# Moving row squares, one transpose and the gate activation in a staged layer kernel

## The diff under test

Item 2 (the rotated queries) is transposed in step 5, not 4, and the third piece of the bias strip is multiplied in step 4, not 5. In step 7 the high and low part of item 4 stand ahead of the squares of item 7, of the gates and of the value slices. The gates are copied out of PSUM with their row scale, and Silu is applied to them in SBUF in step 12; GpSimd waits for that. The squares of the dense keys move from VectorE to ScalarE. ScalarE loads three row tiles before the last two slices of stage 1 and squares five tiles, the last two of them loaded after the first three squares, ahead of the copies to `raw`; the other three are squared in steps 0 to 2, and VectorE finishes the row norms in step 3. Small constants are loaded ahead of the slices of steps 0 and 1, and VectorE prepares its tables before the copies to `raw`.

```diff
...
 ITEM_ORDER = (0, 6, 7, 1, 2, 3, 4, 5, 8, 9)
 SUM_STEP = (0, 1, 2, 4, 5, 6, 7, 8)
-STRIP_STEPS = {1: 0, 2: 1, 5: 2}
-ROW_BUFFERS = 3
-SQUARES = {0: (0,), 1: (1, 2), 2: (3,), 3: (4,), 4: (5,), 5: (6, 7)}
-STATS = {1: (0, 1), 4: (1, 4), 5: (4, MT + 1)}
+STRIP_STEPS = {1: 0, 2: 1, 4: 2}
+ITEM_STEPS = (2, 3, 5, 6, 7, 8, 9, 10, 13, 14)
+ROW_BUFFERS, EARLY_ROWS = 3, 5
+SQUARES = {0: 5, 1: 6, 2: 7}
+STATS_STEP = 3
 def hybrid_layer(nc, xT, x_rows, pT, ln_g, w_in, w_out, w_ple, w_pgate, rel_bias,
...
         x_root, rstd_ready = sem("x_root"), sem("rstd_ready")
         raw_act, raw_dve = sem("raw_act"), sem("raw_dve")
         item_sq, item_red, item_root, item_norm = sem("item_sq"), sem("item_red"), sem("item_root"), sem("item_norm")
-        kb_sum, kb_root, kb_norm = sem("kb_sum"), sem("kb_root"), sem("kb_norm")
+        kb_sq, kb_sum, kb_root, kb_norm = sem("kb_sq"), sem("kb_sum"), sem("kb_root"), sem("kb_norm")
+        gate_silu = sem("gate_silu")
         item_t, item_hi, item_lo = sem("item_t"), sem("item_hi"), sem("item_lo")
         kb_raw, vb_hi, vb_lo, gate_done = sem("kb_raw"), sem("vb_hi"), sem("vb_lo"), sem("gate_done")
         va_end_out, va_end_sum = sem("va_end_out"), sem("va_end_sum")
...
         def item_at(step):
-            return item_sum_at(step - 2) if step - 2 in SUM_STEP else {13: 8, 14: 9}.get(step)
+            return ITEM_STEPS.index(step) if step in ITEM_STEPS else None
         def by_act(slices):
             return [s for s in slices if not by_pool(s)]
...
                 if c0 == KA:
                     sp.dma_start(x_raw(k, 0, SEQ), xT[k * P:(k + 1) * P, :]).then_inc(x_in[k], 16)
                 load_slice(s)
-            for s in range(S_GATES, STEPS[1].stop):
-                load_slice(s)
             for dst, src, arrived in constants:
                 sp.dma_start(dst, src).then_inc(arrived, 16)
-            for s in range(STEPS[1].stop, S_OUT + 2):
+            for s in range(S_GATES, S_OUT + 2):
                 load_slice(s)
             sp.wait_ge(strip_add, 3)
             sp.dma_start(strip_t.ap(), strip_s[:, :]).then_inc(strip_out, 16)
...
                 gt = gates[:, y_cols(g)].rearrange("p (i d) -> p i d", d=HD)
                 gp.wait_ge(den_inv, g + 1)
-                gp.wait_ge(gate_done, 2)
+                gp.wait_ge(gate_silu, 1)
                 gp.tensor_tensor(gt, gt, rden[:, 4 * g:4 * g + 4].unsqueeze(2).broadcast_to([P, 4, HD]), ALU.mult)\
                     .then_inc(gate_div, 1)
...
             act.wait_ge(ones_set, 1)
-            act.activation(small[:, 36:37], ones, ACT.Copy)
+            act.activation(small[:, 36:37], ones, ACT.Sqrt)
             act.wait_ge(gain_in, 16)
...
                     act.wait_ge(x_in[k], 16)
                     act.activation(x_part(0, k, 0, SEQ), x_raw(k, 0, SEQ), ACT.Copy, scale=gT[:, k:k + 1])\
                         .then_inc(x_hi, 1)
+                if s == S_GATES - 2:
+                    for m in range(ROW_BUFFERS):
+                        load_rows(m)
                 hi_slice(s)
-            for step in range(2):
-                for s in by_act(STEPS[step]):
-                    hi_slice(s)
-            for m in range(ROW_BUFFERS):
-                load_rows(m)
-            for m in range(0, 8, 2):
+            def raw_out(m):
                 act.wait_ge(acc_ready, ACC1 + m + 1)
                 act.activation(raw[:, m, :], ps[:, m, :], ACT.Copy).then_inc(raw_act, 1)
+            gate0, gate1 = by_act(STEPS[1])
+            for m in range(ROW_BUFFERS):
+                square_rows(m)
+            for m in range(ROW_BUFFERS, 2 * ROW_BUFFERS):
+                load_rows(m)
+            hi_slice(gate0)
+            for m in range(ROW_BUFFERS, EARLY_ROWS):
+                square_rows(m)
+            for m in range(2 * ROW_BUFFERS, MT):
+                load_rows(m)
+            for m in range(0, 6, 2):
+                raw_out(m)
+            hi_slice(gate1)
+            raw_out(6)
             def item_squares(j):
                 i = ITEM_ORDER[j]
...
                 i = ITEM_ORDER[j]
                 rows = item_rows(i)
                 act.wait_ge(item_red, j + 1)
-                act.wait_ge(stat_sum, 3 if 4 <= i < TILES_A else 2 if 1 <= i < 4 else 1)
+                act.wait_ge(stat_sum, 2 if i == LAST_M else 1)
                 act.activation(ss[rows, i, :], ss[rows, i, :], ACT.Sqrt,
                                bias=eps64[rows, stat_of(i if i < TILES_A else 0)]).then_inc(item_root, 1)
...
             def gates_out():
                 for c in range(2):
                     act.wait_ge(acc_ready, ACC2 + 5 + c)
-                    act.activation(gates[:, 512 * c:512 * c + 512], ps[:, 4 + c, :], ACT.Silu,
+                    act.activation(gates[:, 512 * c:512 * c + 512], ps[:, 4 + c, :], ACT.Copy,
                                    scale=rstd[:, 0:1]).then_inc(gate_done, 1)
+            def kb_square():
+                act.wait_ge(kb_raw, MT // 2)
+                act.wait_ge(item_norm, ITEM_ORDER.index(7) + 1)
+                act.activation(rope_tmp[:, :, :].rearrange("p t n -> p (t n)"),
+                               rawKB[:, :, :, :].rearrange("p m h d -> p (m h d)"), ACT.Square).then_inc(kb_sq, 1)
             for step in range(2 * KT):
                 if step < KT and item_sum_at(step - 1) is not None:
                     item_rooted(item_sum_at(step - 1))
-                if step == 6:
-                    act.wait_ge(stat_sum, 3)
+                if step == STATS_STEP + 1:
+                    act.wait_ge(stat_sum, 2)
                     act.activation(rstd, msx, ACT.Sqrt).then_inc(x_root, 1)
                 if step == KT - 1:
                     act.wait_ge(rstd_ready, 1)
-                    item_squares(7)
                     kv_out()
                     item_rooted(6)
-                if step == KT - 1:
+                    item_high(item_at(step))
+                    item_squares(7)
                     gates_out()
                 if step == KT:
                     item_rooted(7)
...
                     item_squares(item_sum_at(step + 1))
                 for s in slices_of(step):
                     hi_slice(s)
-                if item_at(step) is not None:
+                if item_at(step) is not None and step != KT - 1:
                     item_high(item_at(step))
-                for m in SQUARES.get(step, ()):
-                    square_rows(m)
-                for m in SQUARES.get(step, ()):
-                    if m + ROW_BUFFERS < MT:
-                        load_rows(m + ROW_BUFFERS)
+                if step in SQUARES:
+                    square_rows(SQUARES[step])
+                if step == KT:
+                    kb_square()
                 if step == KT + 1:
                     act.wait_ge(kb_sum, 1)
                     act.activation(ssk, ssk, ACT.Sqrt).then_inc(kb_root, 1)
+                if step == KT + 4:
+                    act.wait_ge(gate_done, 2)
+                    act.activation(gates[:, :], gates[:, :], ACT.Silu).then_inc(gate_silu, 1)
             def va_high(i):
                 m = TILE_ORDER[i]
...
                 dv.tensor_tensor(relb_r[N_BUCKETS:], relb, relb_r[0:N_BUCKETS].bitcast(F32), ALU.subtract)\
                     .then_inc(relb_split, 1)
+            def row_stats(c0, c1):
+                dv.wait_ge(xn_sq, min(c1, MT))
+                if c1 > MT:
+                    link(dv.tensor_copy(msx[0:HD, MT:], msx[P - HD:, MT - 1:MT]))
+                link(dv.tensor_scalar(msx[:, c0:c1], msx[:, c0:c1], 1.0 / D_MODEL, EPS, ALU.mult, ALU.add))
+                dv.tensor_scalar(eps64[:, c0:c1], msx[:, c0:c1], HD * EPS, None, ALU.mult).then_inc(stat_sum, 1)
             dv.wait_ge(gain_in, 16)
             for s in range(S_GATES):
                 _, k, col, _, _ = SLICES[s]
...
                         lo_slice(0)
                 if s:
                     lo_slice(s)
-            for step in range(2):
-                for s in by_act(STEPS[step]):
-                    lo_slice(s)
+            bias_table()
+            tables()
+            gate0, gate1 = by_act(STEPS[1])
+            lo_slice(gate0)
             for m in range(1, 8, 2):
+                if m == 7:
+                    row_stats(0, EARLY_ROWS)
+                    lo_slice(gate1)
                 dv.wait_ge(acc_ready, ACC1 + m + 1)
                 if m == LAST_M:
...
                 dv.tensor_tensor(strip_s[:, n0:n1], strip_bank(b)[:, 0:n1 - n0], strip_s[:, n0:n1], ALU.add)\
                     .then_inc(strip_add, 1)
-            def row_stats(c0, c1):
-                dv.wait_ge(xn_sq, min(c1, MT))
-                if c1 > MT:
-                    link(dv.tensor_copy(msx[0:HD, MT:], msx[P - HD:, MT - 1:MT]))
-                link(dv.tensor_scalar(msx[:, c0:c1], msx[:, c0:c1], 1.0 / D_MODEL, EPS, ALU.mult, ALU.add))
-                dv.tensor_scalar(eps64[:, c0:c1], msx[:, c0:c1], HD * EPS, None, ALU.mult).then_inc(stat_sum, 1)
```

(41 more changed lines are left out.)

## The computation

```python
h = rms_norm(x, ln_g)                                   # x 1024 x 1024, f32
qa, ka, va, ga, qb, kb, vb, gb = split(h @ w_in)         # 8 heads A, 8 query / 2 key heads B, of 64
ya = mixture_of_dilations(rms_norm(qa, qn_a) * scale, rms_norm(ka, kn_a), va, rel_bias)
yb = gqa_dense(rope(rms_norm(qb, qn_b)) * scale, rope(rms_norm(kb, kn_b)), vb)
x = x + concat(ya * silu(ga), yb * silu(gb)) @ w_out
out = x + (p @ w_ple) * sigmoid(x @ w_pgate)
```

## Baseline

| what | value |
|---|---|
| median of 3 runs (lowest, highest) | 209.04 us (208.15, 209.33) |
| profiled execution, time | 209.66 us |
| span shown, slowest core (1) | 207.9 us |
| spans of the cores, shortest to longest | 202.7 to 207.9 us |
| mean granted TensorE clock, core 6 / core 1 | 1.000 / 0.975 |
| busy: PE, DVE, ACT, POOL | 192.7, 152.5, 132.4, 66.3 us |
| rows of x, 512 KB each: median from issue to landing | 7.1 us |

### Profiler output for the unedited kernel

The page is one execution under the profiler, slowest core; times in us unless marked ns, Lnnn a source line. Parts: engine busy times, 40 slices in busy tenths (PEclk is TensorE's granted clock), DMA queues, the critical chain, the costliest instruction groups (busy, mean ns, idle before and its releaser), DMA issues.

```text
span 207.9 us, 3109 instructions; the slowest of 8 cores (202.7 to 207.9 us)
## 1 busy us (share of the span) xinstructions
PE 192.7 (93%) x1061; PEld 161.5 (78%) x1061; DVE 152.5 (73%) x268; ACT 132.4 (64%) x250; POOL 66.3 (32%) x94
## 2 busy tenths in 40 slices
PE   7299999999999969999499999999999899999993
PEld 3278888878897859887378887789998899878792
DVE  4477886721886999997899938689879696497942
ACT  2475756521749989899933056489988797563920
POOL 0000000034703220000000699966697997420000
PEclk9759999999999999999979999999999999999999
DMA  4999999995699997525101520058983802579011
GB/s 82 294 303 313 320 299 345 260 278 147 190 301 308 313 292 231 157 83 165 52 0 51 182 71 5 0 97 205 276 243 69 220 19 86 125 184 330 36 50 50
DMA packets 22671, 36.54 MB, mean 176 GB/s; under 512 B 2352, under 2 KB 9264, under 8 KB 22656
## 3 DMA queue, kind: packets, MB, share of 16 engines
q1 hardware_dynamic: 21360, 32.15, 53.7%
q10 hardware_dynamic: 1296, 4.20, 5.7%
HBM read 35.78 MB, written 0.57 MB: 175 GB/s over the span
## 4 chain that ended last, share of the span: by engine, by line
PE 66%; DVE 13%; ACT 9%; DMA 7%; issue 3%; ACTq 1%; SPq 0%
PE ps L1202 13%; PE ps L1204 12%; PE ps L1203 12%; PE ps L1372 7%; PE ps L1357 6%; PE ps L1264 5%; DVE w_low L907 4%; DMA w_loaded<-w_in_d 3%; PE ps L1331 3%; DMA w_loaded<-w_pgate_d 3%; PE ps L1332 3%; ACT w_high L699 2%; PE ps L1211 1%; PE ps L1210 1%; DVE KTB L1011 1%
## 5 line engine op out<-in xcount | busy, mean ns | idle before, releaser
L1202 PE MATMUL ps<-w_high,hT 128*128 128x512 f32 (+1 forms) x166 | 60.1, 362 | 0.3 <-DVE VB L1033 0.3
L1204 PE MATMUL ps<-w_low,hT 128*128 128x512 f32 (+1 forms) x166 | 59.0, 356 | 0.0
L1203 PE MATMUL ps<-w_high,hT 128*128 128x512 f32 (+1 forms) x166 | 58.8, 354 | 0.0
L907 DVE TENSOR_TENSOR w_low<-w_loaded,w_high 128x512 fp32r<-128x512 f32 x57 | 37.8, 703 | 13.4 <-ACT w_high L699 13.3
L699 ACT ACTIVATE w_high<-w_loaded 128x512 fp32r<-128x512 f32 x57 | 33.5, 624 | 16.7 <-PE ps L1204 5.9
L1202 PEld LDWEIGHTS ps<-w_high,hT 128*128 128x128 f32 x166 | 31.7, 191 | 5.6 <-issue 1.0
L1204 PEld LDWEIGHTS ps<-w_low,hT 128*128 128x128 f32 x166 | 31.5, 190 | 4.8
L1203 PEld LDWEIGHTS ps<-w_high,hT 128*128 128x128 f32 x166 | 31.7, 191 | 4.4
L631 POOL CAST w_high<-w_loaded 128x512 fp32r<-128x512 f32 (+1 forms) x17 | 10.3, 607 | 64.1 <-PE ps L1204 60.0
L1120 DVE TENSOR_TENSOR PT<-ps,PT 128x512 fp32r<-128x512 f32 (+1 forms) x32 | 18.4, 618 | 4.5 <-ACT PT L847 4.5
L943 DVE SCALAR_TENSOR_TENSOR hT<-hT_loaded,small,hT 128x64 fp32r<-128x64 f32 (+2 forms) x17 | 12.8, 751 | 10.4 <-ACT hT L731 5.9
(11 more groups left out here) (199 smaller groups left out, 381.2 us busy)
## 6 DMA issues: line engine op xcount, KB each, us to landing
w_loaded<-w_in_d SPq DMA_DIRECT2D x48, 256.0 KB, 8.9
x_rows<-x_rows_d ACTq DMA_DIRECT2D x8, 512.0 KB, 7.1
hT_loaded<-xT_d SPq DMA_DIRECT2D x7, 512.0 KB, 13.7
w_loaded<-w_out_d SPq DMA_DIRECT2D x13, 256.0 KB, 3.4
w_loaded<-w_pgate_d SPq DMA_DIRECT2D x13, 256.0 KB, 4.5
U<-strip_scratch SPq DMA_DIRECT2D x8, 216.0 KB, 5.2
w_loaded<-w_in_d SPq DMA_DIRECT2D x8, 128.0 KB, 9.4
U<-strip_scratch SPq DMA_DIRECT2D x8, 128.0 KB, 6.2
```

The costliest lines, as they stand in the source:

```text
L907: dv.tensor_tensor(low(s), loaded(s), high(s).bitcast(F32), ALU.subtract).then_inc(w_lo_dve, 1)
L1202: pe.matmul(dst, lhs[0], rhs[0], start=first, stop=False, skip_group_check=skip)
L1203: pe.matmul(dst, lhs[1], rhs[0], start=False, stop=False, skip_group_check=skip)
L1204: return pe.matmul(dst, lhs[0], rhs[1], start=False, stop=last, skip_group_check=skip)
```

## Expected

TensorE was taken to bound the kernel nearly everywhere, losing time in stage 2 only by waits. Gains of 6.2 us would give 202.8 us; 1.5 us of new wait at stage 1's end made it 204.3 us, range 202.0 to 207.5 us.

## On the chip

Slower: a run takes 5.3% more time than it did.

The changed kernel takes 220.05 us (median of 4 runs, 219.45 to 220.41) against 208.61 us for the kernel before: ratio 1.0534, 95% interval 1.0503 to 1.0564. It is 11.4 us slower.

What follows compares the result with a forecast made beforehand.

Steps and rivals of the forecast that it cites:

- the term for the first copy to `raw`: End of stage 1: five squares ahead of the copies put the first at about 56 to 57 us, 1.5 us of new wait.
- The strongest way to slower: Row tiles land at 59 us or later, TensorE stands over 5 us, clock falls: costs 7 to 8 us, about 210.5 us.
- The gain of 6.2 us: Stage 2: two TensorE waits and a clock fall go, 1.7 + 2.9 + 1.6 us, which would give 202.8 us.
- a later transpose of item 2: Stage 2, at 75 us: transposing a step (over 4 us) later removes TensorE's 1.7 us wait for the rotation.
- an earlier low part of item 4: Stage 2, at 100 us: low part ends at about 99.2 us, wanted at about 99.5 us, so the 2.9 us wait goes.
- the clock behind it: After item 4's wait the clock falls from 1.00 to 0.50 for about 3.2 us; avoiding this saves some 1.6 us.
- the gate copies stay in time for these banks: Stage 2: without a table load among the gates, their copies stay in time for the value banks; no separate size given.
- The table load: Stage 2: a 1.28 us load on ScalarE among the gates, part of what delays item 4's low part, no longer stands there.

## Afterwards

### Why the prediction was wrong

The prediction was 204.3 us, with 202.0 to 207.5 us and a chance of 0.07 for slower; the kernel takes 220.05 us, 11.4 us above the one before. A row tile is 512 KB of x.

**Main cause, shown.** ScalarE's list now holds five squares of row tiles ahead of the copies that free the accumulator banks, and it goes through the list in order. The tiles are not there: three land at 49.5 to 53.9 us, two more, loaded only after three squares, at 61.9 and 64.2 us, and TensorE stands for 7.5 to 15.2 us, depending on the core. With nothing but the loads and squares of the row tiles moved, the kernel before took 220.13 us; the change with the row tiles left where they were took 207.55 us; the change with squares that read data already present 207.31 us. So it is the wait for the landing, not the 1.25 us that a square takes.

**The step that failed.** It is the term for the first copy to `raw`: 1.5 us of new wait in the sum, 14.9 us measured on the slowest core. The prediction saw this place and this order. It said that the last two tiles are loaded "at about 48 to 50 us, and land 5 to 7 us later", so that the first copy comes at 56 to 57 us. On core 3 they were loaded at 54.0 us and landed 8 to 10 us later; the first copy came at 65.8 us. The landing time was taken too short in both places. 5 to 7 us lies between the fastest and the median load of the kernel before (5.2 us the fastest of eight on core 1, 7.1 us the median, 11.0 us the slowest). The three loads that the kernel before issues together, at the end of stage 1, took longer: 6.3 to 9.4 us in the median of the three, depending on the core. Issued from 36.7 to 39.3 us, among more weight slices, the first three took 10.1 to 13.5 us in the changed kernel, and the next three, issued from 49.7 to 55.9 us, 9.2 to 10.4 us. What part of this is the batch and what part the slices, no run separates.

The Trainium skill says on the page "DMA: Bandwidth & Descriptors", section "Queues, rings and completion order", that each DMA engine turns between the queues that have work, a packet at a time. The two queues of this kernel, ScalarE's for row tiles and SyncE's for slices, so share the engines. The trace agrees that they share them: from 48 to 66 us on core 3 the queues moved 2.57 and 2.52 MB side by side, at a share of 0.98 to 1.01 until 60 us. Both slowed: the three early tiles took 13.2 us in the median, and the 256 KB slices issued from 38 to 48 us 14.1 us, where in the kernel before, with no row load in that stretch, they took 7.6 us. The turns themselves, packet by packet, no run here shows.

**How the loss is made up.** With five row buffers, so that none of the first five loads waits for a square, the kernel took 214.32 us: the chain square, load, landing is about half of it. With two of the squares behind the copies it took 214.23 us, because the late tiles then held up the items (a wait of 3.0 us behind one of 4.0 us). Early loading of three tiles with all squares late cost 1.5 us (209.05 against 207.55 us), just clear of the noise. And the clock adds: behind 14.9 us of standing, about 5 us of work ran at the lower of its two levels, 0.50 of 2.4 GHz, some 2.6 us.

**The strongest way to slower was named, with its size too small.** It said over 5 us of standing and about 210.5 us, and needed tiles landing at 59 us or later. The second of the two landed at 59.8 to 64.3 us, so past 59 us on every core, and TensorE stood for 7.5 us or more on each. The chance of 0.07 was too low for a term that hung on a landing time near the best that the kernel before shows.

**The gain of 6.2 us: two waits read rightly, what replaces them left out.** The prediction took 6.2 us from a later transpose of item 2 (1.7 us), an earlier low part of item 4 (2.9 us) and the clock behind it (1.6 us), and put nothing in their place. Both waits did go. But with the row tiles in stage 2 as before, ScalarE has item 2's high parts (2.4 us) and two squares in the same step, TensorE waits 2.3 us there, and the clock falls behind this wait instead, 1.7 us of work lost on each core: 1.1 us of gain are left (207.55 us). The row move is what clears that step. Alone it already took the two old waits from 4.6 to 2.7 us and kept the clock at 1.00 behind them, 3.5 of the 6.2 us, which the prediction did not see. With all moves and squares that read data already present, the median core gains about 3 us and the slowest 1.1 us. Small waits take a part: 0.8 and 0.5 us in the changed kernel that were not there before, and one for the value banks that grew from 0.3 to 0.7 us, although the prediction had the gate copies stay in time for these banks. No run here reached 6 us.

**The table load.** Its move was read rightly: 1.28 us at 96.10 us among the gates became 1.28 us at 121.48 us, where the trace shows nobody waiting for it. Two more went that the prediction did not count: the kernel before also loads tables at 61.61 and 100.79 us on core 1, and the changed kernel none between 1.2 and 121.48 us, on core 3. The kernel before with nothing but the row tiles moved still has all three and takes the same time as the changed kernel (220.13 us), so no gain of theirs shows under the stall. The Trainium skill's page "ScalarE: Activation LUTs", section "What ACT_TABLE_LOAD costs", gives 1283 ns for the load, which the trace agrees with, and a drain that makes 2.66 us of it; here the load at 96.10 us began when the work before it ended, at 96.08 us, the next activation began at 97.39 us, and the measured 1.28 us decides.

### What to carry to other kernels

Before a wait for a transfer is put ahead of something in an engine's list, ask what stands behind it: if that frees the accumulators of the bottleneck engine, late landing is lost time of the kernel (here copies that came 4.9 us earlier gave 5.7 us back). Read the landing time from loads that are issued together as yours will be and in a stretch as full, and take the slowest of them; if a buffer must be free first, add the landings up one after another. A kernel's waits are not a sum to be collected either: moving work out of one step into another needs a look at what that step already holds, and a fall of the clock that goes with one wait can come back behind the next.

### What the runs showed of the hardware that had not been expected

- A 512 KB load took 5.2 us at its fastest in the kernel before, and 11 to 14 us on core 3 of the changed kernel when three were issued together at 38.3 us, with slices in the other queue. Five issued together at 38.7 us landed from 50.8 us on, one after another, about 2.3 us apart.
- Issuing is not free: ScalarE's issue of three loads took 1.51 us on all eight cores of the kernel before, and 1.60 to 4.03 us, depending on the core, where the changed kernel has it, some 10 to 14 us earlier; five took 5.30 us on core 3.
- A wait of 2.5 us on one core of eight, with the clock at 0.72 in the window around it, was enough to make that core the slowest by 2.6 us (204.8 against 202.2 us for the next) and to set the kernel's time.
- The clock fell to its lower level behind a wait of 2.9 to 3.0 us in the kernel before on six cores, and not on cores 0 and 6, which had waits of 3.0 and 2.9 us in the same place and a granted clock of 1.00 from 95 to 136 us.
